# One layer of a hybrid encoder on 8 cores: high and low token rows in separate row groups, added at eviction, and turned by plain transposes

## Chip, cores and metric

One Trainium2 chip, 8 of its cores, one launch. Every core runs the same program on its own share of the tokens, with its own copy of all weights read from HBM; the cores don't wait for each other. The metric is the device time in microseconds of the slowest core. The lower, the better.

## What is computed

One inference step of one layer, for a prompt of 256 tokens and a sample of 64 (cut to what matters here):

```python
def mixer(x, ...):
    xn = rmsnorm(x, g_mix)
    (mq, mk, mv, mo, mi, mf, aq, ak, av, iq, ik, iw, cq, gt) = split_in(xn @ w_in)
    h, new_mstate = mlstm_scan(q, k, v, ig, lf, mstate)          # branch A
    branch_a = h * sigmoid(mo)
    branch_b = dsa_attention(rope(aq), rope(iq), iw, ...)        # branch B: top-k keys by an indexer
    branch_c = mem_attend(cq, mem_k, mem_v)                      # branch C: cross-attention
    proj = einsum('btnc,ncd->btnd', stack(branch_a, branch_b, branch_c), w_branch)
    merged = sum(sigmoid(gt) * proj, axis=2)
    return merged @ w_out, ...
h = x + mixer(x);  y = rmsnorm(h + conv_ffn(rmsnorm(h)))         # up-projection, conv of width 3, down-projection
```

All is float32. `D` is 2048, the up-projection is 2 x 5632 wide.

## The kernel before

Each core has 44 own token rows (`R`): 34 of the prompt and 10 of the sample, each with a halo of 2. What only own tokens need (queries, gates, branch projections, output, FFN) is computed for these 44 rows; what all tokens need (keys and values) for all 320 on every core.

**Precision.** fp32 products are made of fp32r products. A weight is split into a high part (ScalarE's cast, `split`, L836) and a low part (VectorE's subtraction, `split`, L1053, written over the raw weight). The own rows are split as well: the stationary of an own matmul has the 44 high parts and behind them the 44 low parts, 88 columns (`H2`). `own_unit` multiplies this stationary with the high weights and with the low weights, both into one PSUM bank, so that rows 0 to 43 hold the sum for the high parts and rows 44 to 87 that for the low parts. Their sum is the wanted result.

**Units and jobs.** The weights come as 588 units of 128 x 1024 floats (512 KB), in the order in which they are used. An own unit is two k-tiles of 512 columns: four matmuls. A ctx unit, for all tokens, is 16 matmuls. A job is a product of 512 columns: 8 units for an own job out of `x`, 4 for a branch projection (`br`), 22 for `down`. `mixed` puts a ctx unit between each few own units, so that the order up to unit 259 is cq/iq with the memory's keys and values, aq, g10 and g11 with ak and av, then pairs of own jobs (g9, g8, g4, g5, mq, g6, g7, mo, br2, g0 to g3) with the four jobs mk and mv, one ctx unit between the last unit of an own job and the first of the next. Behind unit 259 (mv1's last): br1, br0 (units 260 to 291), out (292 to 323), up (324 to 499), down (500 to 587).

**Banks.** `job_list` gives a ctx job three of the four banks, so the own jobs beside it all use bank 0. `begin` makes TensorE wait until the job that had the bank is evicted.

**The ring.** SyncE issues the transfer of unit u when the unit that had its slot is used. `places` gives the slots: ten (`NR`) from the start, ten more behind unit 259, where the x parts lie, and four late ones. From unit 269 on a transfer can so run up to 20 units ahead, later 15 to 19. ScalarE and VectorE split unit u + 4 in slot u (`LEAD`); there are five buffers of high parts (`NH`).

**The end of a job.** The instructions of an engine are in the order of the slots of `schedule`. In slot `j.last`, behind the split of unit `j.last + 4`, ScalarE evicts the 88 rows of the bank to `out_tokens` (`evict`, L868 or, with the RMS factor, L872). Two or three slots later TensorE turns them (`turn`, L625): per 128 features one matmul with `out_tokens` as stationary and a tall double identity `II` (88 x 44) as moving operand, which transposes and adds the high and low rows in one step. It is fp32 and runs as two passes, 8 in all. Then ScalarE or VectorE takes the turned tile (`take`). For aq and iq GpSimd first rotates the evicted rows (`rope_own`).

For ctx jobs the low parts of the 64 sample tokens go their own way already: ScalarE evicts them to `lo_rows` (called `sample_lo_rows` in the trace, L892), and VectorE adds them while it evicts the high ones (L1115). This addition is not an own job's.

The critical lines of SyncE and TensorE:

```python
            for j in range(NU):
                if BEFORE[j] is not None:
                    sp.wait_ge(s.w_used, BEFORE[j] + 1)
...
                for f in range(4):
                    last = mm(TB[:, f * w:f * w + w], gs[0:m, j.n % 2, f * P:f * P + P], both)
```

## Time and profile before

| | us |
|---|---|
| median of two runs | 1094.89 (1093.84, 1095.94) |
| the profiled execution, slowest core | 1095.23 |
| its span, core 7 | 1093.5 |
| spans of the eight cores | 1083.2 to 1093.5 |
| TensorE busy | 944.6 |
| VectorE busy | 876.0 |
| ScalarE busy | 733.1 |
| GpSimd busy | 104.1 |
| moved | 321.74 MB, mean 294 GB/s |

The span runs from the first to the last instruction of a core; the time of the execution has some 1.7 us around it. Busy times are sums over the whole span: a share says little about a kernel with stages, and TensorE's busy time has the modelled ends of pipelined matmuls in it. The mean granted clock of core 7 was 0.947 of full speed.

### The profile page before, as it was taken

To read this page: it belongs to the slowest core of one execution; us is meant where nothing else is said; L and a number is where in the kernel's file an instruction comes from. 1 tells how busy PE (TensorE), PEld (TensorE's weight loads), DVE (VectorE), ACT (ScalarE), POOL (GpSimd) and SP (SyncE) were. 2 spreads that over 40 slices of the span, in tenths; PEclk is the share of its full clock that TensorE was granted. 3 is DMA by queue.
4 is the path that set the end of the run, shared out by engine and by line. 5 is a ranking of instruction groups with operands and counts; after the bars stand their busy time and mean duration, and the time that the engine had idled before them with its cause. 6 is when DMAs were issued, how large, how long until landed. Compare 5 with 4: busy or idle time off the path is not lost.

```text
span 1093.5 us, 12726 instructions; the slowest of 8 cores (1083.2 to 1093.5 us)
## 1 busy us (share of the span) xinstructions
PE 944.6 (86%) x4385; PEld 657.6 (60%) x4385; DVE 876.0 (80%) x1082; ACT 733.1 (67%) x964; POOL 104.1 (10%) x110
## 2 busy tenths in 40 slices
PE   3798997999998999999999998787777877777776
PEld 1787775886666777677776564454444454444443
DVE  5898668666998787667767999888888988888776
ACT  2744456575666566557755777888788788866674
POOL 6556012240000000200000000000000000000000
PEclk9999998998998999899997998999988899989998
DMA  8897779896897899579999999999999999999993
GB/s 269 279 320 244 233 202 275 229 307 216 283 290 251 266 295 309 177 242 311 322 334 331 312 340 326 341 329 337 333 325 343 328 332 334 326 340 328 337 334 140
DMA packets 88711, 321.74 MB, mean 294 GB/s; under 512 B 10375, under 2 KB 10579, under 8 KB 88136
## 3 DMA queue, kind: packets, MB, share of 16 engines
q1 hardware_dynamic: 86200, 312.69, 87.9%
q0 software_dynamic: 2448, 8.25, 2.6%
q8 instruction: 35, 0.57, 0.2%
q14 instruction: 28, 0.23, 0.1%
HBM read 316.48 MB, written 4.42 MB: 293 GB/s over the span
## 4 chain that ended last, share of the span: by engine, by line
PE 46%; DMA 23%; DVE 21%; ACT 6%; issue 3%; SPq 1%; ACTq 0%; DVEq 0%
PE bank L521 45%; DMA w_raw<-in_w 14%; DVE w_lo L1053 10%; DMA w_raw_more<-in_w 5%; DMA w_raw_late<-in_w 4%; ACT w_hi L836 3%; DVE w_lo_more L1053 3%; ACT conv L924 1%; PE bank L524 1%; DVE score L1273 1%; DVE conv L1184 1%; DVE w_lo_late L1053 1%; DVE conv L1178 1%; DVE top L1271 1%; DVE score L1261 0%
## 5 line engine op out<-in xcount | busy, mean ns | idle before, releaser
L1053 DVE TENSOR_TENSOR w_lo<-w_raw,w_hi 128x1024 fp32r<-128x1024 f32 (+1 forms) x449 | 553.1, 1265 | 125.1 <-ACT w_hi L836 122.1
L836 ACT CAST w_hi<-w_raw 128x1024 fp32r<-128x1024 f32 (+1 forms) x449 | 456.1, 1044 | 179.7 <-PE bank L521 103.2
L521 PE MATMUL bank<-w_hi,h_parts 128*88 128x512 f32 x352 | 156.4, 444 | 57.6 <-DVE w_lo L1053 32.6
L521 PE MATMUL bank<-w_hi,x_own_parts 128*88 128x512 f32 x336 | 139.2, 414 | 22.2 <-DVE w_lo L1053 21.4
L521 PE MATMUL bank<-w_lo,x_own_parts 128*88 128x512 f32 x336 | 135.6, 404 | 0.0
L521 PEld LDWEIGHTS bank<-w_hi,h_parts 128*88 128x88 f32 x352 | 59.1, 168 | 117.9 <-DVE w_lo L1053 52.2
L1053 DVE TENSOR_TENSOR w_lo_more<-w_raw_more,w_hi 128x1024 fp32r<-128x1024 f32 x83 | 99.1, 1221 | 12.4 <-ACT w_hi L836 11.7
L521 PE MATMUL bank<-w_hi,y_parts 128*84 128x512 f32 x176 | 77.1, 438 | 23.1 <-DVE w_lo L1053 12.9
L836 ACT CAST w_hi<-w_raw_more 128x1024 fp32r<-128x1024 f32 x83 | 85.1, 1050 | 17.0 <-DMA w_raw_more<-in_w 14.9
L521 PEld LDWEIGHTS bank<-w_hi,x_own_parts 128*88 128x88 f32 x336 | 53.5, 159 | 52.1 <-DVE w_lo L1053 18.1
L521 PE MATMUL bank<-w_lo,h_parts 128*88 128x512 f32 x188 | 81.4, 433 | 0.0
L521 PE MATMUL bank<-w_hi,x_hi 128*128 128x512 f32 (+2 forms) x192 | 73.9, 385 | 5.2 <-DVE w_lo L1053 3.8
L1053 DVE TENSOR_TENSOR w_lo_late<-w_raw_late,w_hi 128x1024 fp32r<-128x1024 f32 x56 | 66.9, 1222 | 11.2 <-ACT w_hi L836 10.8
L521 PE MATMUL bank<-w_hi,x_lo 128*128 128x512 f32 (+2 forms) x192 | 71.7, 373 | 0.0
L521 PE MATMUL bank<-w_lo,x_hi 128*128 128x512 f32 (+2 forms) x192 | 71.5, 372 | 0.0
L836 ACT CAST w_hi<-w_raw_late 128x1024 fp32r<-128x1024 f32 x56 | 58.0, 1049 | 18.7 <-DMA w_raw_late<-in_w 17.8
L521 PEld LDWEIGHTS bank<-w_lo,x_own_parts 128*88 128x88 f32 x336 | 53.7, 160 | 21.2 <-issue 1.3
L521 PEld LDWEIGHTS bank<-w_hi,y_parts 128*84 128x84 f32 x176 | 27.9, 159 | 61.9 <-DVE w_lo L1053 30.7
L521 PEld LDWEIGHTS bank<-w_hi,x_hi 128*128 128x128 f32 x192 | 38.3, 199 | 15.1 <-DVE w_lo L1053 6.3
L521 PE MATMUL bank<-w_lo,y_parts 128*84 128x512 f32 x110 | 44.8, 407 | 0.0
L521 PE MATMUL bank<-mem_hi,w_hi 128*128 128x256 f32 x128 | 37.5, 293 | 8.3 <-DVE mem_lo L1064 6.0
L521 PEld LDWEIGHTS bank<-consts,out_tokens 88*128 88x128 f32 x296 | 38.4, 191 | 7.8 <-ACT out_tokens L868 3.4
(330 smaller groups left out, 1519.0 us busy)
## 6 DMA issues: line engine op xcount, KB each, us to landing
w_raw<-in_w SPq DMA_DIRECT2D x441, 512.0 KB, 9.0
w_raw_more<-in_w SPq DMA_DIRECT2D x83, 512.0 KB, 14.5
w_raw_late<-in_w SPq DMA_DIRECT2D x56, 512.0 KB, 17.0
w_raw<-in_w SPq DMA_DIRECT2D x8, 344.0 KB, 5.9
x_raw<-in_xT SPq DMA_DIRECT2D x2, 1280.0 KB, 11.1
mem_raw<-in_memT SPq DMA_DIRECT2D x4, 512.0 KB, 12.1
mem_kT<-in_cache_mem_kT POOLq DMA_DIRECT2D x1, 1024.0 KB, 9.8
cache_mem_v<-in_cache_mem_v POOLq DMA_DIRECT2D x1, 1024.0 KB, 14.1
```

Source lines behind the costliest of these rows:

```text
L521: return pe.matmul(out, lhsT, rhs, start=first, stop=last)
L524: return pe.transpose(out, in_, ident[0:in_.shape[0], 0:in_.shape[0]])
L836: act.copy(whi[:, u % NH, 0:FLOATS[u]], raw_of(u)).then_inc(s.w_hi, 1)
L924: act.activation(cb[:, j.i % 2, f, :], in_[:, f, HALO:R], ACT.Identity, bias=ccols[:, 3, k:k + 1], scale=ccols[:, 2, k:k + 1])
L1053: dve.tensor_tensor(lo_of(u), raw_of(u), f32(whi[:, u % NH, 0:FLOATS[u]]), ALU.subtract).then_inc(s.w_lo, 1)
L1178: own_.did(dve.scalar_tensor_tensor(c[:, f, :], u[:, f, 1:R - 1], ccols[:, 1, k0 + f:k0 + f + 1], c[:, f, :], ALU.mult, ALU.add))
L1184: last = dve.scalar_tensor_tensor(c[:, f, :], u[:, f, 0:R - 2], ccols[:, 0, k0 + f:k0 + f + 1], c[:, f, :], ALU.mult, ALU.add)
L1271: own_.did(dve.max(top8[0:H2, :], score[0:H2, :]))
L1273: own_.did(dve.match_replace(score[0:H2, :], top8[0:H2, :], score[0:H2, :], TAKEN))
```

## The change

For the jobs whose result is a plain sum of the two row groups (`SUMMED`: cq, mq, mo, g, aq, iq, br0, br1, br2; 33 of 63 own jobs) the low parts now stand from column 64 of the stationary on (`LO`), with zeros in columns 44 to 63. The stationary has 108 columns (`HL`), and the low rows come out on partitions 64 to 107. ScalarE evicts only these to `lo_rows` (with the RMS factor where there is one), then VectorE evicts the high rows to `out_tokens` and adds `lo_rows` in the same instruction. `out_tokens` has 44 rows then, and `turn` makes four plain transposes of them. GpSimd rotates 44 rows in place of 88. `rows_read` makes ScalarE wait until the last user of `lo_rows` has been read. out, up and down are as before. The wider stationaries take memory (x and the three branches), and the ring has nine slots in place of ten.

```diff
+LO = 64
+HL = LO + R
+SUMMED = ("cq", "mq", "mo", "g", "aq", "iq", "br0", "br1", "br2")
...
-NR, NH = 15-5, 5
+NR, NH = 9, 5
...
-        xo, xst = r("x_own", [KT, R]), r("x_own_parts", [KT, H2], F32R)
+        xo, xst = r("x_own", [KT, R]), r("x_own_parts", [KT, HL], F32R)
...
-        bst = [r(f"branch_parts{b}", [8, H2], F32R) for b in range(3)]
+        bst = [r(f"branch_parts{b}", [8, HL], F32R) for b in range(3)]
...
-        ROWS = [H2 if j.name != "down" else 2 * RF for j in OWN]
+        ROWS = [HL if j.name in SUMMED else H2 if j.name != "down" else 2 * RF for j in OWN]
+
+        def rows_read(eng, j):
+
+            before = max((i for i in JOBS if (i.name in SUMMED or i.kind == "ctx") and i.last < j.last), key=lambda i: i.last, default=None)
+            if before is not None:
+                eng.wait_ge(s.ctx_out if before.kind == "ctx" else s.evicted, before.n + 1)
...
+                if j.name in SUMMED:
+                    for f in range(4):
+                        last = turn_(TB[:, f * R:f * R + R], gs[0:R, j.n % 2, f * P:f * P + P])
+                    last.then_inc(s.turned, 1)
+                    return
...
+                    if j.name in SUMMED:
+                        rows_read(act, j)
+                        in_ = G[j.banks[0]][LO:HL, :]
+                        if j.name in INPUT:
+                            ins = act.copy(lo_rows[0:R, :], in_)
+                        else:
+                            act.wait_ge(s.inv, 1)
+                            ins = act.activation(lo_rows[0:R, :], in_, ACT.Identity, scale=v1[LO:HL, 2, :])
+                        ins.then_inc(s.lo_rows_out, 1)
+                        return
...
-                for n in range(2):
-                    last = dve.tensor_reduce(sqd[:, n * R:n * R + R], xsq[:, :, :].rearrange("p k t -> p t k"), AX.X, ALU.add)
-                last.then_inc(s.own_squares, 1)
+                own_.did(dve.tensor_reduce(sqd[:, 0:R], xsq[:, :, :].rearrange("p k t -> p t k"), AX.X, ALU.add))
+                own_.settle()
+                dve.tensor_copy(sqd[:, R:LO], sqd[:, 0:LO - R])
+                dve.tensor_copy(sqd[:, LO:HL], sqd[:, 0:R]).then_inc(s.own_squares, 1)
...
+                if j.name in SUMMED:
+
+                    if j.n >= 2:
+                        dve.wait_ge(s.turned, j.n - 1)
+                    dve.wait_ge(s.lo_rows_out, j.n + 1)
+                    out, in_ = gs[0:R, j.n % 2, :], G[j.banks[0]][0:R, :]
+                    scale = 1.0 if j.name in INPUT else v1[0:R, 2, :]
+                    dve.scalar_tensor_tensor(out, in_, scale, lo_rows[0:R, :], ALU.mult, ALU.add).then_inc(s.evicted, 1)
+                    return
...
             def caches(_):
 
                 pool.wait_ge(s.c_lo, CHD)
+                for b in range(2):
+                    pool.memset(f32(bst[b][:, :, R:LO]), 0.0).then_inc(s.gaps, 1)
...
+            pool.memset(f32(xst[:, :, R:LO]), 0.0).then_inc(s.gaps, 1)
+            pool.memset(f32(bst[2][:, :, R:LO]), 0.0).then_inc(s.gaps, 1)
```

On TensorE the order of the instructions stays; only what a turn is made of changes. On ScalarE each eviction keeps its place. VectorE gets a row per job. At the end of aq0, the job that holds bank 1 when ak is to begin, VectorE's rows before are (the two last are the splits of units 67, 68 and 69; 69 is one of ak's, with 688 floats):

```order
L1215 TENSOR_SCALAR c_probs<-c_probs,c_stats 44x512
L1083 TENSOR_TENSOR x_lo<-x_raw,x_hi 128x1024
L1084 TENSOR_TENSOR x_sample_parts<-x_raw,x_sample_parts 128x4x64
L1053 TENSOR_TENSOR w_lo<-w_raw,w_hi 128x1024 x2
L1053 TENSOR_TENSOR w_lo<-w_raw,w_hi 128x688
```

and now:

```order
L1251 TENSOR_SCALAR c_probs<-c_probs,c_stats 44x512
L1110 TENSOR_TENSOR x_lo<-x_raw,x_hi 128x1024
L1111 TENSOR_TENSOR x_sample_parts<-x_raw,x_sample_parts 128x4x64
L1079 TENSOR_TENSOR w_lo<-w_raw,w_hi 128x1024
L1141 SCALAR_TENSOR_TENSOR out_tokens<-bank,own_rms,sample_lo_rows 44x512
L1079 TENSOR_TENSOR w_lo<-w_raw,w_hi 128x1024
L1079 TENSOR_TENSOR w_lo<-w_raw,w_hi 128x688
```

The new eviction stands behind the split of unit 67, in front of that of unit 68.

In the selection (`MAX` and `MATCH_REPLACE` are one round of the top-k) VectorE's rows around the end of g8 are, before:

```order
L1273 MATCH_REPLACE score<-top_146,score 88x576
L1053 TENSOR_TENSOR w_lo<-w_raw,w_hi 128x1024 x3
L1271 MAX top_146<-score 88x8
L1273 MATCH_REPLACE score<-top_146,score 88x576
```

and now:

```order
L1309 MATCH_REPLACE score<-top_146,score 88x576
L1079 TENSOR_TENSOR w_lo<-w_raw,w_hi 128x1024
L1141 SCALAR_TENSOR_TENSOR out_tokens<-bank,own_rms,sample_lo_rows 44x512
L1079 TENSOR_TENSOR w_lo<-w_raw,w_hi 128x1024 x2
L1307 MAX top_146<-score 88x8
L1309 MATCH_REPLACE score<-top_146,score 88x576
```

One row more between three splits, at each of the four job ends in this stretch.

In the branch projections VectorE's rows at the end of a br1 job (`merged_part` and `merged` are the two merge steps of the job before) are, before:

```order
L1132 SCALAR_TENSOR_TENSOR merged_part<-gate_tanh,bank 128x176
L1135 TENSOR_TENSOR merged<-merged,merged_part 128x176
L1053 TENSOR_TENSOR w_lo_more<-w_raw_more,w_hi 128x1024 x4
L1132 SCALAR_TENSOR_TENSOR merged_part<-gate_tanh,bank 128x176
```

and now:

```order
L1168 SCALAR_TENSOR_TENSOR merged_part<-gate_tanh,bank 128x176
L1171 TENSOR_TENSOR merged<-merged,merged_part 128x176
L1079 TENSOR_TENSOR w_lo_more<-w_raw_more,w_hi 128x1024 x2
L1141 SCALAR_TENSOR_TENSOR out_tokens<-bank,sample_lo_rows 44x512
L1079 TENSOR_TENSOR w_lo_more<-w_raw_more,w_hi 128x1024 x2
L1168 SCALAR_TENSOR_TENSOR merged_part<-gate_tanh,bank 128x176
```

The addition stands in the middle of the four splits. With nine slots in the ring the transfers' waits move too: unit 294 waits for unit 280 where it waited for 274, and unit 295 for 281 where it waited for 280.

## Rows read from the trace of the kernel before

**Rows 1.** Busy time by stage (columns in its first line)

```profile
core 7: us, PE busy (x) PEld busy (x) DVE busy (x) ACT busy (x) POOL busy (x), PEclk, DMA share, GB/s
280.00:340.00 60.00, 55.19 (x255) 40.11 (x253) 57.84 (x75) 34.27 (x41) 0.00 (x0) 1.00 0.90 298
...
440.00:500.00 60.00, 57.67 (x283) 43.51 (x283) 40.18 (x37) 34.21 (x46) 6.92 (x3) 0.94 0.66 214
500.00:560.00 60.00, 59.59 (x275) 44.38 (x274) 46.12 (x40) 43.13 (x48) 0.00 (x0) 1.00 0.99 326
600.00:640.00 40.00, 37.49 (x181) 24.33 (x181) 39.02 (x51) 31.18 (x41) 1.13 (x2) 1.00 1.00 322
640.00:1060.00 420.00, 333.37 (x1334) 197.36 (x1334) 364.14 (x530) 328.61 (x440) 1.63 (x3) 0.93 1.00 333
```

**Rows 2.** Chain of waits, 340 to 500 us: start, us, what

```profile
343.90 18.67 PE bank L521 x82
...
450.48 0.99 PE bank L524 x6
...
455.64 44.27 PE bank L521 x232
```

**Rows 3.** Timeline of VectorE in the selection: start, us, engine, line, op

```profile
299.17 3.50 DVE L1053 TENSOR_TENSOR w_lo<-w_raw,w_hi 128x1024 fp32r<-128x1024 f32 x3
302.58 0.75 DVE L1271 MAX8 top<-score 88x8 f32<-88x576 f32 x1
```

**Rows 4.** Timeline of TensorE at an old turn

```profile
282.66 0.40 PE L521 MATMUL bank<-w_lo,x_own_parts 128*88 128x512 f32 x1
282.89 0.99 PE L521 MATMUL bank<-consts,out_tokens 88*128 88x44 f32 x8
...
283.99 0.40 PE L521 MATMUL bank<-w_lo,x_own_parts 128*88 128x512 f32 x1
```

**Rows 5.** Timeline of TensorE at four transposes of branch C

```profile
202.36 0.39 PE L521 MATMUL bank<-w_lo,x_own_parts 128*88 128x512 f32 x1
202.67 0.45 PE L524 MATMUL bank<-consts,c_probs 44*128 44x44 f32 x4
...
203.32 0.32 PE L521 MATMUL bank<-w_hi,x_lo 128*128 128x344 f32 x1
```

**Rows 6.** Timeline of TensorE, stationary of 128 columns

```profile
280.14 0.39 PE L521 MATMUL bank<-w_hi,x_hi 128*128 128x512 f32 x1
280.37 0.39 PE L521 MATMUL bank<-w_hi,x_lo 128*128 128x512 f32 x1
```

**Rows 7.** Durations of one tile's instructions, ns min/median/max: old eviction, low-row addition

```profile
L872 ACT ACTIVATE out_tokens<-bank,own_rms x21: 672/679/696, 53.9 to 560.6; 88x512 f32<-88x512 f32 x21
...
L1115 DVE SCALAR_TENSOR_TENSOR v_tokens<-bank,x_rms,sample_lo_rows x2: 742/742/743, 501.9 to 565.3; 64x512 f32<-64x512 f32 x2
```

**Rows 8.** Timeline of all engines at aq0's eviction

```profile
181.99 2.62 DVE L1053 TENSOR_TENSOR w_lo<-w_raw,w_hi 128x1024 fp32r<-128x1024 f32 x2
...
182.07 0.65 PE L521 MATMUL bank<-w_hi,x_hi 128*128 128x344 f32 x1 [1.42 <-ACT out_tokens L872]
```

**Rows 9.** Timeline of ScalarE at g10's eviction

```profile
225.72 1.05 ACT L836 CAST w_hi<-w_raw 128x1024 fp32r<-128x1024 f32 x1 [1.03 <-DMA w_raw<-in_w]
226.68 0.68 ACT L872 ACTIVATE out_tokens<-bank,own_rms 88x512 f32<-88x512 f32 x1
```

**Rows 10.** Timeline of ScalarE, evictions of g3 and out0

```profile
559.65 1.05 ACT L836 CAST w_hi<-w_raw 128x1024 fp32r<-128x1024 f32 x1 [0.89 <-DMA w_raw<-in_w]
...
634.44 0.57 ACT L868 COPY out_tokens<-bank 88x512 f32<-88x512 f32 x1
```

**Rows 11.** Timeline of SyncE's queue: start, us, transfers issued

```profile
606.31 12.34 SPq L491 DMA_DIRECT2D w_raw<-in_w  x10
```

**Rows 12.** Busy time around the decay factors (columns as in rows 1)

```profile
444.00:449.00 5.00, 5.00 (x12) 3.86 (x13) 4.00 (x4) 2.74 (x5) 0.00 (x0) 0.50 0.23 89
450.00:466.00 16.00, 16.00 (x99) 12.35 (x97) 11.25 (x9) 8.24 (x14) 6.92 (x3) 1.00 0.51 164
```

More of the change, by code:

```diff
@@ L292, in __init__ @@
             sem("ikeyT"), sem("ikey_lo"), sem("ikey"), sem("keysT"), sem("keys"), sem("iw_psum"))
-        self.iw, self.logits, self.logits_new, self.relu, self.score, self.scored = (
-            sem("iw"), sem("logits"), sem("logits_new"), sem("relu"), sem("score"), sem("scored"))
-        self.selected, self.k_roped, self.i_roped, self.q_scored, self.q_max, self.q_exp = (
-            sem("selected"), sem("k_roped"), sem("i_roped"), sem("q_scored"), sem("q_max"), sem("q_exp"))
+        self.iw, self.logits, self.logits_new, self.relu, self.score, self.lo_rows_out = (
+            sem("iw"), sem("logits"), sem("logits_new"), sem("relu"), sem("score"), sem("lo_rows_out"))
+        self.gaps, self.k_roped, self.i_roped, self.q_scored, self.q_max, self.q_exp = (
+            sem("gaps"), sem("k_roped"), sem("i_roped"), sem("q_scored"), sem("q_max"), sem("q_exp"))
         self.q_prob, self.q_turned, self.q_pT, self.q_valued, self.q_hi, self.q_lo = (
@@ L422, in layer @@
         acc, part = r("merged", [KT, R]), r("merged_part", [4, R])
-        gcols, consts = r("norm_gains", [4, KT]), r("consts", [2 * P + R + H2])
+        gcols, consts = r("norm_gains", [4, KT]), r("consts", [2 * P + R])
         ident, ones = consts[:, 0:P], consts[:, P:2 * P]
-        II, II2 = consts[0:H2, 2 * P:2 * P + R], consts[0:H2, 2 * P + R:2 * P + R + H2]
+        II = consts[0:H2, 2 * P:2 * P + R]
         II42 = r("combine_ffn", [RF])
@@ L429, in layer @@
         flags = r("flags", [2])
-        sqd = r("own_square_sum", [H2])
+        sqd = r("own_square_sum", [HL])
         v1, vm_, vx = r("own_rms", [3, 1]), r("mem_rms", [3, 2]), r("x_rms", [4, 3])
@@ L536, in begin @@
                     pe.wait_ge(s.x_st, 1)
+                    pe.wait_ge(s.gaps, 2)
+                if j.name == "br1" and j.i == 0:
+                    pe.wait_ge(s.gaps, 4)
                 if j.name == "br0" and j.i == 0:
@@ L546, in own_unit @@
                 st = {"out": mst, "up": x2st, "down": yst, "br0": bst[0], "br1": bst[1], "br2": bst[2]}.get(j.name, xst)
-                m = 2 * RF if j.name == "down" else H2
+                m = ROWS[j.n]
                 out = G[j.banks[0]][0:m, :]
@@ L599, in sums @@
                     pe.wait_ge(s.own_squares, 1)
-                    last = mm(M[0][0:H2, 0:1], sqd[:, :], one)
+                    last = mm(M[0][0:HL, 0:1], sqd[:, :], one)
                 elif i == 1:
@@ L613, in sums @@
                     pe.wait_ge(s.h_square, 1)
-                    last = mm(M[0][0:H2, 0:1], sqd[:, :], one)
+                    last = mm(M[0][0:H2, 0:1], sqd[:, 0:H2], one)
                 last.then_inc(s.summed, 1)
@@ L849, in rms @@
             def rms(i):
-                v, n = ((v1, H2), (vm_, P), (vr, P), (vx, P), (v2, H2), (vf, P))[i]
+                v, n = ((v1, HL), (vm_, P), (vr, P), (vx, P), (v2, H2), (vf, P))[i]
                 act.wait_ge(s.var, i + 1)
@@ L866, in evict @@
                     out, in_ = gs[0:m, j.n % 2, :], G[j.banks[0]][0:m, :]
-                    if j.name in ("out", "down") or j.name in INPUT:
+                    if j.name in ("out", "down"):
                         ins = act.copy(out, in_)
                     else:
-                        v = v2 if j.name == "up" else v1
-                        act.wait_ge(s.inv, 5 if j.name == "up" else 1)
-                        ins = act.activation(out, in_, ACT.Identity, scale=v[0:m, 2, :])
+                        act.wait_ge(s.inv, 5)
+                        ins = act.activation(out, in_, ACT.Identity, scale=v2[0:m, 2, :])
                     ins.then_inc(s.evicted, 1)
@@ L889, in evict @@
                         act.activation(out, in_, ACT.Identity, scale=vx[:, v, t:t + 1])
-                    act.wait_ge(s.ctx_out, j.n)
+                    rows_read(act, j)
                     last = act.activation(lo_rows[0:TS, 0:j.cols], row_block(j)[TS:P, :], ACT.Identity,
@@ L1086, in rms @@
             def rms(i):
-                v, n = ((v1, H2), (vm_, P), (vr, P), (vx, P), (v2, H2), (vf, P))[i]
-                total = (M[0][0:H2, 0:1], M[1][:, 0:2], M[2][:, 0:NMEM], M[1][:, 0:3], M[0][0:H2, 0:1], M[1][:, 0:RF])[i]
+                v, n = ((v1, HL), (vm_, P), (vr, P), (vx, P), (v2, H2), (vf, P))[i]
+                total = (M[0][0:HL, 0:1], M[1][:, 0:2], M[2][:, 0:NMEM], M[1][:, 0:3], M[0][0:H2, 0:1], M[1][:, 0:RF])[i]
                 dve.wait_ge(s.summed, i + 1)
@@ L1371, in _ @@
             dve.wait_ge(s.x_hi, 1)
-            lo_part(xst[:, :, R:H2], xg[:, :, :], xst[:, :, 0:R], s.x_st)
+            lo_part(xst[:, :, LO:HL], xg[:, :, :], xst[:, :, 0:R], s.x_st)
             for u in range(LEAD):
@@ L1432, in rope_own @@
                 pool.wait_ge(s.evicted, j.n + 1)
-                x = heads(gs[0:H2, j.n % 2, :], h)[:, :, 0:d // 4].rearrange("p h (e w) -> p h e w", e=2)
-                rotate(x, ropeo[0:H2, 0, at:at + w], ropeo[0:H2, 1, at:at + w], turned_part(H2, h, d, rot[0:H2, :]))
+                x = heads(gs[0:R, j.n % 2, :], h)[:, :, 0:d // 4].rearrange("p h (e w) -> p h e w", e=2)
+                rotate(x, ropeo[0:R, 0, at:at + w], ropeo[0:R, 1, at:at + w], turned_part(R, h, d, rot[0:R, :]))
                 pool.sem_inc(s.roped, 1)
@@ L1569, in shape_tables @@
     every = np.arange(T)
-    consts = np.zeros((P, 2 * P + R + H2), np.float32)
+    consts = np.zeros((P, 2 * P + R), np.float32)
     consts[:, 0:P] = np.eye(P)
@@ L1573, in shape_tables @@
     consts[0:H2, 2 * P:2 * P + R] = np.tile(np.eye(R), (2, 1))
-    consts[0:H2, 2 * P + R:] = np.tile(np.eye(R), (2, 2))
     own = np.zeros((3 * P, R2), np.float32)
```

6 lines of the change are left out of this document (3 added, 3 removed).

## The prediction

> **What bounds the kernel now.** I read the busy time by stage first, then the chain of waits, then single timelines. The reader should see three regimes in the stage table [rows 1]. Up to about 500 us the DMA share is under 1 (0.90 in the selection, 0.66 from 440 to 500 us), so transfers stop now and then because the ring of weight slots is full: something on the cores is the bound. From 500 us on the share is 0.99 to 1.00, until the last weights are in: the transfers are the bound, at 333 GB/s, that is 524,288 bytes / 333 GB/s = 1.57 us for each weight unit. In that regime nothing that the engines save comes back as time, unless it makes the transfers start earlier; the end of the kernel is the moment at which saturation begins, plus the units still to be brought, plus a fixed tail. So I add up shifts of that moment, and then holes that open in the saturated part.
>
> Before 500 us the chain of waits is on TensorE for most of the time; 16 pieces of it between 343.90 and 499.91 us are TensorE's, the first and the last of them shown [rows 2]. Between about 273 and 343 us it is VectorE: 57.84 us busy of 60 [rows 1]. There the top-k selection runs, 0.75 us for each maximum, between batches of three splits of 3.50 us [rows 3].
>
> The profiled execution took 1095.23 us (span 1093.5), 0.3 us above the median of 1094.89; I make the sum against the former.
>
> **The turn becomes cheaper on TensorE.** 33 of the 63 own jobs are of the changed kind (cq 2, iq 1, aq 2, g 12, mq 2, mo 2, br 12). The old turn is 8 passes (two for each of the four fp32 matmuls). From the last ordinary matmul before it, which starts at 282.66 us, to the second one behind it, at 283.99 us, is 1.33 us [rows 4]; two ordinary matmuls at the usual spacing of 0.23 us come off, and 0.87 us are left. The new turn has a twin in the trace: four transposes of 44 x 128 in the softmax of branch C. From 202.36 to 203.32 us is 0.96 us [rows 5], less 0.23 and less 0.16 (a matmul of 344 columns): 0.57 us. I take a saving of 0.30 us a turn, between 0 (if the transposes bring a pause) and 0.87.
> It is worth time only where TensorE is the bound and before saturation. By the chain these are the turns of cq0, cq1, iq, aq0, aq1, g10, g11, g5, mq0, mq1, g6, g7, mo0, mo1 and three of br2, 17 in all: 17 x 0.30 = **-5.1 us**. The other 16 lie in the VectorE stretch or behind transfers.
> The wider stationary (108 columns for 88) costs nothing: the matmuls on 128 columns start 0.23 us apart as well [rows 6], as those on 88 do.
>
> **The eviction now takes two engines.** ScalarE's part stays as long as it was (0.68 us for 512 columns [rows 7]), since its time does not hang on the rows. New is one VectorE instruction per job. Its nearest row is the same operation with the same kinds of operand on 64 rows, 0.74 us [rows 7]; on 44 rows I take 0.72. Bounds: 0.5 to 0.8. What it costs depends on who waits:
> (a) In the selection stretch VectorE is the bound, so each of the four evictions there (g9, g8, g4, g5) lies on the path: 4 x 0.72 = **+2.9 us** (0 if VectorE's gaps take it in, 3.2 at most).
> (b) aq0. The ctx job ak needs bank 1, which aq0 holds, and TensorE waits for that eviction: 1.42 us idle up to 182.07, when ScalarE has finished [rows 8]. In the new order VectorE first makes the split that starts at 181.99 (first of two, 1.3 us) and then evicts: 182.0 + 1.3 + 0.7 = 184.0 in place of 182.07. **+2.0 us** (0.8 to 2.6). GpSimd's rotation and the turn behind it start later by the same amount.
> (c) g10. ScalarE waits for a transfer, splits at 225.72, and evicts at 226.68 [rows 9]; g11 needs the same bank and TensorE waits. VectorE must now make the split that ScalarE hands over at 226.8 (1.27 us) and then evict: 228.8 in place of 227.4. **+1.4 us**.
> (d) In the stretches that TensorE bounds, one ctx unit of 16 matmuls (16 x 0.23 = 3.7 us) runs between the end of a job and the next one in its bank. The eviction now ends about 2.0 us after ScalarE's starts (split 1.25, add 0.72), where it was 0.68. It fits, at nothing. If that cover were gone, each of some ten jobs would lose up to 1.3 us. VectorE's new wait for ScalarE holds up only the splits behind it, and TensorE has up to four split units in hand.
> (e) The reuse of the one buffer of low rows adds a wait on ScalarE; the jobs lie four units or more apart, so nothing.
>
> **A slot less in the ring.** Where the ring goes from full to empty, one unit fewer has been banked: one transfer, 1.57 us. This happens twice. The first is around 220 us: ak's units are light (344 columns), so transfers that paused before come to be late, and before 225.72 ScalarE waits 1.03 us for one [rows 9]; what is late there is on the chain, through g10: **+1.6 us**. The second time is the start of saturation at about 500 us, where the end of the kernel hangs directly on how far ahead the transfers are: **+1.6 us**. Below: 0, if TensorE's saving empties the ring at another place. Above: if nine slots don't hold the queue full through the four g jobs between 500 and 563 us, up to a unit for each, 6.3.
>
> **Holes behind 563 us.** The last wide job ends at 563 us; ten more slots come free. The unit that lands at 559.65 is number 262 [rows 10], so the transfer of unit 295 would begin at 559.65 + 32 x 1.57 = 609.9. It may be issued when unit 280 is done, at 606.31 [rows 11]: 3.6 us to spare. With nine slots it is unit 294 that waits for unit 280, and it should begin at 608.3. Unit 280 comes later by the four br1 evictions on VectorE, which is the bound there (39.02 us busy of 40 [rows 1]): 606.3 + 4 x 0.72 = 609.2. With some 1.5 us from issue to first data (an estimate: the spare time with which the issues before it showed no hole) the hole is 2.4 us. Then the br0 evictions add 4 x 0.72: unit 313 waits for 299, done at 634.3 [rows 10] + 5.8 = 640.1, against 608.3 + 19 x 1.57 = 638.1 + 2.4 already lost: another 0.8. **+3.2 us** (0 to 6). Later TensorE and VectorE are faster than the transfers again, and a lead of 14 to 18 units for 15 to 19 costs nothing.
>
> The rest is off the path: two small memsets on GpSimd, one reduction and two copies in place of two reductions while VectorE waits for its first weights, 45 KB less of constants.
>
> **Sum.** -5.1 + 2.9 + 2.0 + 1.4 + 1.6 + 1.6 + 3.2 = +7.6 us, 1095.2 + 7.6 = 1102.8; by the median 1102.5. I say 1102, since most of the bounds reach further down than up.
>
> **A rule on the clock.** The granted clock was 0.50 between 444 and 449 us, behind a wait of TensorE for the decay factors, and 1.00 from 450 to 466 [rows 12], with three groups of six transposes in that stretch (the first of them in [rows 2]): transposes between matmuls did not bring the clock down. The Trainium skill (TensorE: Matmul & The Clock Gate, Part 4: PE-mode transpose) says that transposes do not count as activity in the way that matmuls do. By that rule the change, which puts 132 transposes for as many matmuls, could drop the clock; that is the third rival.
>
> **Rivals.**
> 1. Faster: the evictions hide and the ring's slot is not missed. Then only the turns remain, 1095.2 - 5.1 = 1090. For it: VectorE is busy for only 40.18 of 60 us from 440 to 500 [rows 1]. Against it: it is not idle where the evictions (a) fall. It decides if no wait of ScalarE for transfers at 223 us grows.
> 2. Slower, by a ring that runs dry: nine slots are too few between 500 and 563 us and in the hole behind. +6.3 in place of +1.6, and 6 in place of 3.2: 1102.8 + 4.7 + 2.8 = 1110. Against it: when unit 262 lands, TensorE is at unit 258, so that with ten slots 263 to 268 are issued and not landed; with nine that is one unit fewer and still five.
> 3. Slower, by the clock: longer waits at (b) and (c), or the transposes, halve the clock more often. At half clock 12 matmuls take 5.00 us [rows 12], 0.42 each where 0.23 is usual, so such a stretch costs 2.3 us; three to six new ones: 1102.8 + 7 to 14 = 1110 to 1117.
> 4. The change does not give what it says on TensorE: a turn of transposes costs 0.87 too. 1102.8 + 5.1 = 1108.
>
> **Chances.** Forecast (1097 to 1106) 0.50; rival 1, below 1095, 0.16, with 0.06 between; rival 2 0.12; rival 3 0.08; rival 4 0.08. The likeliest one's own range is 1097 to 1106. For 8 in 10 I take in most of rivals 1, 2 and 4: 1091 to 1112. A measurement of this kernel can tell about 2% from no change, 22 us; all cases but the far end of rival 3 lie within it: faster 0.02, same 0.94, slower 0.04.
>
> **What would show it.** Right: in the profile after, 132 transposes of 44 x 128 and turns of about 0.56 us; 33 VectorE additions of about 0.72 us; TensorE waits for VectorE at aq0 some 2 us longer; ScalarE's wait for transfers at about 225 us longer; saturation starts some 4 us later, at unit 269 for 270; the DMA share dips once between 606 and 616 us. Wrong: an end before 1095 with the selection stretch no longer than now; a DMA share under 0.97 between 500 and 563; the granted clock low in new places; TensorE waiting for evictions in the g and m jobs, by (d).

## The result and the profile after

The changed kernel takes 1103.76 us (median of 31 runs, 1101.20 to 1113.82), the kernel before 1094.74 us in 30 runs beside it. In some executions of either kernel a part of the cores has a lower granted clock and takes longer; the medians have these executions in them, every ratio leaves them out. The ratio is 1.0078, with a 95% interval from 1.0060 to 1.0095: 8.5 us slower. The forecast was 1102 us, with 1097 to 1106 as the likeliest cause's range. The number held. Two prices in it did not: a wait of TensorE for the rotation of aq1 was priced at nothing, and the hole in the transfers behind 563 us at about half of what it is.

The profiled execution is that of core 4, span 1102.1 us (the other seven 1097.1 to 1101.2). Busy time by stage in it, to be laid beside [rows 1]:

```profile
core 4: us, PE busy (x) PEld busy (x) DVE busy (x) ACT busy (x) POOL busy (x), PEclk, DMA share, GB/s
280.00:340.00 60.00, 51.47 (x221) 37.58 (x219) 59.11 (x74) 32.96 (x37) 0.00 (x0) 0.99 0.87 284
...
500.00:560.00 60.00, 57.47 (x245) 42.80 (x244) 46.51 (x42) 41.33 (x44) 0.00 (x0) 0.97 0.98 318
...
600.00:640.00 40.00, 34.16 (x140) 23.29 (x141) 38.42 (x51) 28.48 (x37) 1.14 (x2) 0.87 0.88 277
640.00:1060.00 420.00, 338.18 (x1346) 201.61 (x1345) 364.86 (x532) 326.47 (x439) 1.63 (x3) 0.92 1.00 332
```

In the selection VectorE is now nearly full on this core, 59.11 us of 60 (57.5 to 59.1 over the eight cores), where core 7 before had 57.84. From 600 to 640 us the DMA share is 0.88 where it was 1.00: 40 x 0.12 = 4.8 us in which nothing is brought. Over the eight cores the median rate in this stretch is 280 GB/s where it was 327.5, which is 40 x 47.5 / 333 = 5.7 us of transfers.

The GB/s of 20 us windows, added up from the start of the span, show when the loss arises. Against the kernel before, the mean core of this execution is 4.4 us of transfers behind at 500 us, 6.0 at 600, 11.7 at 640, and still 11.7 at 1060. The forecast without its hole was a lateness of 7.6 - 3.2 = 4.4 us at the start of saturation.

The durations of one tile's instructions (ns, min/median/max) answer to [rows 7]:

```profile
L533 PE MATMUL bank<-consts,out_tokens x132: 226/233/332, 58.6 to 630.8; 44*128 44x44 f32 x132
...
L1141 DVE SCALAR_TENSOR_TENSOR out_tokens<-bank,own_rms,sample_lo_rows x21: 733/736/739, 53.4 to 563.4; 44x512 f32<-44x512 f32 x21
L1141 DVE SCALAR_TENSOR_TENSOR out_tokens<-bank,sample_lo_rows x12: 673/675/679, 468.7 to 629.8; 44x512 f32<-44x512 f32 x12
```

There are 33 additions of 0.736 or 0.675 us, against the 0.72 of the forecast. TensorE's timeline at g9's turn answers to [rows 4] and [rows 5]:

```profile
283.71 0.39 PE L530 MATMUL bank<-w_lo,x_own_parts 128*108 128x512 f32 x1
284.04 0.44 PE L533 MATMUL bank<-consts,out_tokens 44*128 44x44 f32 x4
284.41 0.48 PE L530 MATMUL bank<-w_hi,x_own_parts 128*108 128x512 f32 x1
284.73 0.40 PE L530 MATMUL bank<-w_lo,x_own_parts 128*108 128x512 f32 x1
```

From 283.71 to 284.73 is 1.02 us; less two spacings of 0.23 it is 0.56 us where the old turn cost 0.87. The timelines at aq0 and at g10 answer to [rows 8] and [rows 9]:

```profile
178.40 1.22 DVE L1079 TENSOR_TENSOR w_lo<-w_raw,w_hi 128x1024 fp32r<-128x1024 f32 x1
...
179.54 0.73 DVE L1141 SCALAR_TENSOR_TENSOR out_tokens<-bank,own_rms,sample_lo_rows 44x512 f32<-44x512 f32 x1
...
180.33 0.66 PE L530 MATMUL bank<-w_hi,x_hi 128*128 128x344 f32 x1 [3.27 <-DVE out_tokens L1141]
...
227.59 0.68 ACT L888 ACTIVATE sample_lo_rows<-bank,own_rms 44x512 f32<-44x512 f32 x1
227.59 1.23 DVE L1079 TENSOR_TENSOR w_lo<-w_raw,w_hi 128x1024 fp32r<-128x1024 f32 x1 [0.22 <-ACT w_hi L853]
...
228.74 0.74 DVE L1141 SCALAR_TENSOR_TENSOR out_tokens<-bank,own_rms,sample_lo_rows 44x512 f32<-44x512 f32 x1
...
229.53 0.76 PE L530 MATMUL bank<-w_hi,x_own_parts 128*108 128x512 f32 x1 [2.19 <-DVE out_tokens L1141]
```

TensorE waits 3.27 us at aq0 where it waited 1.42: +1.85, with the split ahead of the addition, as (b) said. At g10 it is 1.94 us from the start of ScalarE's eviction to TensorE's next matmul, and again one split stands between the two halves. In the kernel before, on core 7, it was 0.73 us, from 226.68 [rows 9] to 227.41:

```profile
227.41 0.46 PE L521 MATMUL bank<-w_hi,x_own_parts 128*88 128x512 f32 x1 [0.78 <-ACT out_tokens L872]
```

So g10 costs 1.2 us by these rows. Point (d) held where it mattered: between 340 and 500 us no ordinary matmul waits for one of the new evictions (cores 4 and 5). Behind 500 us one does now and then (1.84 us at 531.39 on core 4), but there the transfers are the bound.

**A wait that the forecast did not have.** I then read the chain of waits of each core. Of the kernel before on core 5, from 196 us:

```profile
195.90 3.72 PE bank L521 x20
199.62 0.37 PE bank L524 x4
199.99 26.24 PE bank L521 x158
```

and of the changed kernel on core 5:

```profile
198.48 0.37 PE bank L533 x4
198.85 4.56 PE bank L530 x24
203.41 2.00 issue
205.41 0.43 PE bank L533 x4
205.85 12.66 PE bank L530 x62
...
218.53 6.63 DMA w_raw<-in_w
```

Where TensorE ran for 26 us without a stop, it now stands still for 2.00 us in front of four transposes. These are the turn of aq1. Every one of the eight cores has this wait, 1.98 to 2.03 us long. "Issue" names no releaser, so the reader has to look for who writes `out_tokens`: GpSimd, which rotates aq1's rows. The timeline of that engine, kernel before, core 5, with ScalarE's eviction ahead of it and TensorE's turn behind it:

```profile
200.06 0.68 ACT L872 ACTIVATE out_tokens<-bank,own_rms 88x512 f32<-88x512 f32 x1
...
200.82 0.46 POOL L1419 TENSOR_TENSOR rotating<-out_tokens,rope_own 88x128 f32<-88x128 f32 x1 [17.15 <-ACT out_tokens L872]
201.25 1.09 POOL L1420 TENSOR_TENSOR out_tokens<-out_tokens,rope_own 88x128 f32<-88x128 f32 x1
202.41 1.19 POOL L1422 TENSOR_TENSOR out_tokens<-out_tokens,rotating 88x64 f32<-88x64 f32 x1
203.57 0.32 POOL L1423 TENSOR_TENSOR out_tokens<-out_tokens,rotating 88x64 f32<-88x64 f32 x1
...
204.40 0.98 PE L521 MATMUL bank<-consts,out_tokens 88*128 88x44 f32 x8
```

Changed kernel, core 5, with the two halves of the eviction ahead of it:

```profile
199.01 0.69 ACT L888 ACTIVATE sample_lo_rows<-bank,own_rms 44x512 f32<-44x512 f32 x1
...
200.48 0.73 DVE L1141 SCALAR_TENSOR_TENSOR out_tokens<-bank,own_rms,sample_lo_rows 44x512 f32<-44x512 f32 x1
...
201.29 1.39 POOL L1455 TENSOR_TENSOR rotating<-out_tokens,rope_own 44x128 f32<-44x128 f32 x1 [17.95 <-DVE out_tokens L1141]
202.65 0.46 POOL L1456 TENSOR_TENSOR out_tokens<-out_tokens,rope_own 44x128 f32<-44x128 f32 x1
203.18 1.18 POOL L1458 TENSOR_TENSOR out_tokens<-out_tokens,rotating 44x64 f32<-44x64 f32 x1
204.32 0.94 POOL L1459 TENSOR_TENSOR out_tokens<-out_tokens,rotating 44x64 f32<-44x64 f32 x1
```

Before, ScalarE began the eviction at 200.06 and GpSimd was done at 203.89, 3.8 us later; TensorE came to the turn at 204.40, half a microsecond after that. Now it is 199.01 to 205.26, 6.3 us, and TensorE is there at 203.41. The half microsecond of cover is gone and 2.0 us are missing. Of the 2.4 us by which the rotation ends later, 1.5 are the later eviction (it begins 2.28 us behind ScalarE's start where it was 0.76) and 0.9 are the rotation itself, 3.97 us for 3.07. What follows is in the busy time of the same core, the kernel before first, then the changed one (columns as above):

```profile
206.00:215.00 9.00, 9.00 (x59) 8.34 (x59) 4.98 (x11) 5.46 (x8) 3.67 (x6) 1.00 0.90 293
```

```profile
206.00:215.00 9.00, 9.00 (x40) 8.57 (x41) 1.83 (x3) 2.81 (x5) 4.02 (x8) 0.64 0.49 151
```

Behind the wait the granted clock is at its lower level, 1.2 GHz (0.50 from 206 to 210 us), TensorE starts 40 matmuls where it started 59, the ring stays full, and the transfers stop for half the time. They are late a moment later: the chain of this core has 6.63 us of DMA at 218.53.

### The profile page after: what moved, and what is told of

It reads as the page before. It is cut to its first block, busy times and chain, and to the rows that moved or that the text cites. A ratio compares the mean times of both kernels' runs of the same rounds, so it can differ in the third digit from the quotient of the medians.

```text
span 1102.1 us, 12535 instructions; the slowest of 8 cores (1097.1 to 1102.1 us)
## 1 busy us (share of the span) xinstructions
PE 940.2 (85%) x4253; PEld 657.0 (60%) x4253; DVE 893.6 (81%) x1116; ACT 739.9 (67%) x964; POOL 103.0 (9%) x114
## 4 chain that ended last, share of the span: by engine, by line
PE 42%; DMA 28%; DVE 19%; ACT 6%; issue 4%; SPq 1%; ACTq 0%; DVEq 0%
PE bank L530 40%; DMA w_raw<-in_w 21%; DVE w_lo L1079 9%; DMA w_raw_more<-in_w 5%; ACT w_hi L853 3%; DVE w_lo_more L1079 2%; PE bank L533 2%; ACT conv L950 1%; DMA w_raw_late<-in_w 1%; DVE out_tokens L1141 1%; DVE score L1309 1%; DVE conv L1220 1%; DVE conv L1214 1%; DVE top L1307 1%; SPq L500 1%
## 5 line engine op out<-in xcount | busy, mean ns | idle before, releaser
L1079 DVE TENSOR_TENSOR w_lo<-w_raw,w_hi 128x1024 fp32r<-128x1024 f32 (+1 forms) x440 | 540.9, 1259 | 121.6 <-ACT w_hi L853 118.7
L853 ACT CAST w_hi<-w_raw 128x1024 fp32r<-128x1024 f32 (+1 forms) x440 | 448.1, 1043 | 177.9 <-PE bank L530 88.3
L530 PE MATMUL bank<-w_hi,h_parts 128*88 128x512 f32 x352 | 159.6, 453 | 51.5 <-DVE w_lo L1079 29.2
L530 PE MATMUL bank<-w_hi,x_own_parts 128*108 128x512 f32 x336 | 143.1, 426 | 31.3 <-DVE w_lo L1079 20.2
L530 PE MATMUL bank<-w_lo,x_own_parts 128*108 128x512 f32 x336 | 137.8, 410 | 0.0
L1079 DVE TENSOR_TENSOR w_lo_more<-w_raw_more,w_hi 128x1024 fp32r<-128x1024 f32 x88 | 104.6, 1221 | 11.8 <-ACT w_hi L853 11.2
L853 ACT CAST w_hi<-w_raw_more 128x1024 fp32r<-128x1024 f32 x88 | 90.5, 1046 | 26.2 <-DMA w_raw_more<-in_w 20.7
L530 PE MATMUL bank<-w_hi,y_parts 128*84 128x512 f32 x176 | 75.9, 431 | 27.4 <-DVE w_lo L1079 15.6
L530 PEld LDWEIGHTS bank<-w_hi,x_own_parts 128*108 128x108 f32 x336 | 60.4, 180 | 59.6 <-DVE w_lo L1079 16.2
L530 PEld LDWEIGHTS bank<-w_lo,x_own_parts 128*108 128x108 f32 x336 | 60.8, 181 | 16.5
L530 PEld LDWEIGHTS bank<-w_hi,y_parts 128*84 128x84 f32 x176 | 27.3, 155 | 67.4 <-DVE w_lo L1079 32.3
L530 PE MATMUL bank<-w_lo_more,h_parts 128*88 128x512 f32 x100 | 45.5, 455 | 0.0
L530 PE MATMUL bank<-w_hi,branch_parts 128*108 128x512 f32 x96 | 42.5, 443 | 0.5 <-DVE out_tokens L1141 0.5
```

Of the source, the lines that this page charges most:

```text
L530: return pe.matmul(out, lhsT, rhs, start=first, stop=last)
L853: act.copy(whi[:, u % NH, 0:FLOATS[u]], raw_of(u)).then_inc(s.w_hi, 1)
L1079: dve.tensor_tensor(lo_of(u), raw_of(u), f32(whi[:, u % NH, 0:FLOATS[u]]), ALU.subtract).then_inc(s.w_lo, 1)
```

## The experiments

The table gives stages by ScalarE's first eviction of mem_v's second half (V1), ak, av, mk's two (K0, K1), mv's second (V3) and up's first (U0), in us, each the median over eight cores of the profiled run (of e4, over cores 2 to 7). The stage from ak to av, 29.2 to 31.4 us in all of them, is left out.

| kernel | ratio, 95% interval | V1-ak | av-K0 | K0-V3 | V3-U0 |
|---|---|---|---|---|---|
| before | 1 | 65.6 | 80.0 | 223.6 | 119.3 |
| changed | 1.0078 (1.0060 to 1.0095) | 70.7 | 82.8 | 221.8 | 125.6 |
| e1 | 1.0055 (1.0032 to 1.0079) | 65.9 | 80.0 | 223.7 | 121.1 |
| e2 | 1.0064 (1.0041 to 1.0088) | 70.6 | 82.8 | 220.1 | 120.2 |
| e3 | 1.0045 (1.0030 to 1.0061) | 69.9 | 82.8 | 220.0 | 118.6 |
| e4 | 1.0032 (1.0005 to 1.0059) | 69.9 | 80.0 | 219.8 | 119.3 |
| e5 | 1.0063 (1.0042 to 1.0084) | 67.4 | 82.8 | 219.6 | 125.5 |
| e6 | 0.9951 (0.9931 to 0.9970) | 64.2 | 80.0 | 219.4 | 118.7 |
| e7 | 0.9969 (0.9956 to 0.9983) | 66.0 | 80.0 | 219.4 | 118.9 |
| e8 | 1.0143 (1.0119 to 1.0167) | 71.6 | 82.8 | 221.8 | 124.8 |
| e9 | 0.9981 (0.9968 to 0.9993) | 64.4 | 80.0 | 223.5 | 119.6 |
| e10 | 0.9984 (0.9970 to 0.9998) | 64.9 | 80.0 | 221.3 | 120.3 |
| e11 | 0.9975 (0.9962 to 0.9988) | 66.3 | 80.0 | 219.5 | 119.8 |
| e12 | 1.0036 (1.0021 to 1.0050) | 67.3 | 80.0 | 220.2 | 124.7 |

A thousandth is 1.1 us. The difference of two ratios is uncertain by 2 to 4 thousandths; a stage is read to some 0.5 us (an estimate). The ratio is from 4 to 31 runs of a kernel and the stages are from one of them, so the two need not agree.

**e1: the ring alone.** The kernel before, with one line changed:

```diff
-NR, NH = 15-5, 5
+NR, NH = 9, 5
```

> The kernel before with nine slots in place of ten, nothing else. Theory of the prediction: the ring alone costs one transfer (1.57 us) at about 220 us and one at the start of saturation, and opens no hole behind 563 us, since unit 280 is done 2.0 us before the transfer of unit 294 is due. +3.2 us against before, ratio 1.003, DMA share 1.00 from 600 to 640 us. Rival 1 (the slot is not missed): 0, ratio 1.000. Rival 2 (the ring alone makes the whole loss, the additions on VectorE nothing): +8.5 us, ratio 1.008, DMA share about 0.88 from 600 to 640 us as in the changed kernel.

1.0055 is 6.0 us, between the 1.003 of the forecast and the 1.008 of rival 2. The DMA share from 600 to 640 us is 1.00 (core 4), so the hole is not the ring's. In the stages nothing is lost up to V3 and 1.8 us behind it; the term of 1.6 us at 220 us is not there (65.9 for 65.6). The profiled run is the fastest of e1, 1095.07 us, and where the rest of the 6.0 us lies is open.

**e2: br1 and br0 as before.** The changed kernel, with these eight jobs in the old form:

```diff
-SUMMED = ("cq", "mq", "mo", "g", "aq", "iq", "br0", "br1", "br2")
+SUMMED = ('cq0', 'cq1', 'iq0', 'aq0', 'aq1', 'g10', 'g11', 'g9', 'g8', 'g4', 'g5', 'g6', 'g7', 'g0', 'g1', 'g2', 'g3', 'mq0', 'mq1', 'mo0', 'mo1', 'br2_0', 'br2_1', 'br2_2', 'br2_3')
+WIDE = ('br2',)
...
```

From here on `SUMMED` names single jobs, and the branches in `WIDE` have the stationary of 108 columns. The lines that read the two are left out.

> The changed kernel, with br1 and br0 (eight jobs behind 563 us) as before: 88 columns, evicted by ScalarE alone, turned by matmuls; still nine slots. The sum of the prediction has 3.2 us for the hole behind 563 us, and the trace of the changed kernel shows 4.8 us (12% of 40 us). If the additions on VectorE make it, it closes: 3.2 to 4.8 us less than the changed kernel, ratio to before 1.0035 to 1.005, DMA share 0.97 or more from 600 to 640 us. Rival (the hole is the ring's own): no difference to the changed kernel, ratio 1.008, share still about 0.88.

V3-U0 falls from 125.6 to 120.2 us, and the DMA share from 600 to 640 us is 0.98 on core 4:

```profile
600.00:640.00 40.00, 37.46 (x176) 23.60 (x176) 39.05 (x49) 32.22 (x42) 1.13 (x2) 1.00 0.98 318
```

The median rate of the cores in this stretch is 324 GB/s again. So the hole comes with the new form of these eight jobs. Their additions are what that form adds on VectorE, which is busy for 39.05 us of the 40; e2 takes back their stationaries and turns as well, so the additions are not tested by themselves. The ratio fell by 1.4 thousandths only, less than its uncertainty of some 3: what the hole costs the whole kernel is not measured by it.

**e3: ring of ten, only the jobs on x.** 21 jobs have the new form, no br. The memory for the tenth slot comes from the branches' narrower stationaries and from two small tiles that share theirs with others; e4, e6, e7 and e11 have the same layout, e10 the same with nine slots.

```diff
-SUMMED = ("cq", "mq", "mo", "g", "aq", "iq", "br0", "br1", "br2")
+SUMMED = ('cq0', 'cq1', 'iq0', 'aq0', 'aq1', 'g10', 'g11', 'g9', 'g8', 'g4', 'g5', 'g6', 'g7', 'g0', 'g1', 'g2', 'g3', 'mq0', 'mq1', 'mo0', 'mo1')
+WIDE = ()
...
-NR, NH = 9, 5
+NR, NH = 10, 5
...
```

> Ten slots; the 21 jobs out of x in the new form, all twelve br jobs in the old one. Theory: no ring loss, no hole; of the sum stay 2.9 (selection) + 2.0 (aq0) + 1.4 (g10) - 14 turns x 0.30 = +2.1 us against before, ratio 1.002. Rival (the additions hide before 500 us): -4.2 us, ratio 0.996.

**e4: the same without the six jobs that were priced as losses** (aq0, g10, g9, g8, g4, g5 evicted and turned in the old way, from 108 columns; 15 jobs new). Against e3:

```diff
-SUMMED = ('cq0', 'cq1', 'iq0', 'aq0', 'aq1', 'g10', 'g11', 'g9', 'g8', 'g4', 'g5', 'g6', 'g7', 'g0', 'g1', 'g2', 'g3', 'mq0', 'mq1', 'mo0', 'mo1')
+SUMMED = ('cq0', 'cq1', 'iq0', 'aq1', 'g11', 'g6', 'g7', 'g0', 'g1', 'g2', 'g3', 'mq0', 'mq1', 'mo0', 'mo1')
```

> As the one with the 21 x jobs, but the six whose addition was put on the path (g9, g8, g4, g5 in the selection, aq0, g10) are evicted in the old way (108 rows, one matmul turn). Theory: twelve cheaper turns are left that lie where TensorE is the bound (cq0, cq1, iq, aq1, g11, mq0, mq1, g6, g7, mo0, mo1; g5 not): 11 x 0.30 = -3.3 us against before, ratio 0.997. Rival (a cheaper turn gives nothing, since something else bounds those stretches too): 0, ratio 1.000.

Both were slower than I expected: 1.0045 for 1.002, and 1.0032 for 0.997. (One run of 1108.18 us lifts e4's ratio; the medians of the runs in that ratio, 1094.52 against 1092.52 us, give 1.0018.) In e4 every priced loss is undone, the selection is back at 80.0 us, K0-V3 is 3.8 us shorter, and still V1-ak is 69.9 for 65.6. So 4.3 us were lost there to something that my sum did not have, and it was not the ring, nor aq0, nor g10. That sent me to the chain of waits of the single cores, and to aq1. Its wait is in e3 and e4 too, 1.99 and 1.98 us on core 5.

**e5: the whole change, aq's turns two units later.**

```diff
-            late = 3 if j.name in ("aq", "iq") else ...
+            late = 5 if j.name == "aq" else 3 if j.name == "iq" else ...
```

> The changed kernel with one edit: the turns of aq0 and aq1 stand five units behind their job's last unit, not three. Theory A (found in the profile of the changed kernel, not in the prediction): aq1's turn is reached by TensorE before GpSimd has rotated the rows, since the eviction ends about 1 us later and GpSimd starts from it; TensorE stands idle for 2.0 us at 203.4 us and runs at a granted clock of 0.50 for about 5 us behind it, and together that is the 3 to 4.5 us by which the stage from mem_v's second eviction to ak's is longer. Then here the idle time is gone, the clock is 1.00 from 200 to 220 us, ak's eviction comes 3 to 4 us earlier than the 229.0 us of the changed kernel, and the ratio falls from 1.0078 to about 1.0045. Rival B: the stage is longer because of the additions at aq0 and g10 or because transfers are late; then ak stays at about 229 and the ratio at 1.0075 to 1.008. Rival C: the stage is shorter by 3 to 4 us but the start of saturation takes it back (ratio 1.007).

**e6: e4 with the same edit.**

> The kernel of e4 (ring of ten; additions only in the 15 jobs where they were expected to be covered) with the turns of aq0 and aq1 five units behind. Theory A: as above, ak's eviction from 227.8 to about 224.5 us, the ratio from 1.0032 to 0.999 or 1.000, with a selection stretch of 80 us and a saturation that starts at the time of the kernel before. Rival B: 1.003 as e4. Rival D: what TensorE saves in turns does come through to the end, ratio 0.997.

**e7: e4 with aq1 in the old form too** (no edit of `late`).

```diff
-SUMMED = ('cq0', 'cq1', 'iq0', 'aq1', 'g11', ...
+SUMMED = ('cq0', 'cq1', 'iq0', 'g11', ...
```

> The kernel of e4 with aq1 evicted, rotated and turned in the old way as well (one eviction of 108 rows by ScalarE, GpSimd's rotation straight behind it, four two-pass turns). Theory A: the wait for GpSimd is gone here too, by another way, ak's eviction at 224.5 to 225.5 us, the ratio 0.999 to 1.001. Rival B: as e4, 1.003. If moving the turn helps (e6) and this does not, the wait is not from the later start of the rotation.

e6 is the test. Its chain on core 5 has no wait any more in front of either turn:

```profile
199.23 0.37 PE bank L544 x4
199.60 9.80 PE bank L541 x60
209.40 0.37 PE bank L544 x4
209.77 15.74 PE bank L541 x90
```

and the busy time of that core from 206 us shows the upper clock level and transfers that go on:

```profile
206.00:215.00 9.00, 9.00 (x55) 7.97 (x54) 5.66 (x11) 6.40 (x9) 3.71 (x7) 1.00 0.97 272
```

V1-ak falls by 5.7 us against e4, the ratio from 1.0032 to 0.9951. GpSimd's rotation is as slow as in the changed kernel (202.04 to 206.04 us); nothing waits for it. e7 removes the same wait by the other way and gets 0.9969 and 66.0 us, 3.9 us less in V1-ak. These two edits share only this wait, so it is shown as the cause of the 4.3 us that were lost there. Of e6's 5.7 us, 1.2 come from the move itself (e9, below). e5 says the same of the stage in the whole change: V1-ak falls by 3.3 us, 2.1 without what the move brings by itself. Its ratio falls by 1.5 thousandths only, with an uncertainty of some 3, so what the wait costs the changed kernel in the end is not measured. Its chain on core 5 goes over to a transfer of 8.34 us at 213.86. So does e7's, with ten slots, for 9.62 us, and e6's does not, so whether rival C is part of it stays open.

**e8: each new turn's transposes made twice** (132 more).

```diff
-                    for f in range(4):
+                    for f in (0, 1, 2, 3, 0, 1, 2, 3):
```

> The changed kernel with the four transposes of each new turn made twice (132 more transposes of 44 x 128). This measures the price of the transposes and on how many turns the end hangs. Forecast's view: each costs 0.09 to 0.10 us, four 0.37 us; 17 turns lie where TensorE is the bound, so 17 x 0.37 = 6.3 us, ratio 1.0078 + 0.0058 = 1.0135. Rival E: transposes bring a pause of their own (1 us a turn): 1.023. Rival F: TensorE's time in turns is worth little, since the transfers or VectorE give the pace: 1.008 to 1.010.

Eight in a row take 0.62 us where four take 0.37, so four more cost 0.25, not 0.37:

```profile
362.61 0.69 PE L533 MATMUL bank<-consts,out_tokens 44*128 44x44 f32 x8
363.23 1.23 PE L530 MATMUL bank<-akT,a_qT 128*88 128x512 f32 x4
```

The ratio rose by 6.5 thousandths, 7.1 us, with an uncertainty of some 3; by the price just read, 17 turns give 4.2 us and all 33 give 8.3. The stages do not show it: V1-ak is 0.9 us longer, but from V1 to U0 the profiled run takes no longer than the changed kernel's. Rival E (a pause at each turn) is excluded; on how many turns the end hangs is not settled by this run.

**e9: the control, the kernel before with aq's turns later.** The edit of e5, on the kernel before.

> The kernel before (ring of ten, all turns old) with the turns of aq0 and aq1 five units behind their job. It is the control for e6: if the new place of the turns is worth something by itself, e6's gain is not the change's. Theory A: the wait for GpSimd did not exist here (TensorE had no idle time at aq1's turn), so this is 1.000, from 0.998 to 1.001, and e6's 0.995 is what the cheaper turns give once nothing is lost. Rival G: the move alone gives 0.995 to 0.997, and the cheaper turns give next to nothing.

0.9981, at the edge of what theory A gave: there was a small wait in the kernel before as well (its chain on core 2 has 1.10 us of issue ahead of aq0's turn), and the later place takes it away. So of e6's gain 1.9 thousandths are the move's and 3.0, or 3.3 us, what the change gives in the 15 jobs, each with an uncertainty of some 2. Eleven of e6's new turns lie on TensorE's path before saturation, and 11 x 0.31 = 3.4. The stages put 4.1 us of it into K0-V3, where ten new turns lie (3.1 us at 0.31), and only 0.2 into V1-ak. That it is the cheaper turns fits, then; no run separates them from the rest of the new form.

**e10: e6 with nine slots. e11: e6 with aq0 and g10 new. e12: e5 with g9, g8, g4, g5 old.**

> The kernel of e6 with nine slots in the ring for ten: what the slot is worth where everything else is covered. By the forecast's two terms (1.6 us at the start of saturation, 1.6 us at 220 us) and e1 (5.5 thousandths, 6.0 us with the hole behind 563 us): ratio 0.9951 + 0.003 to 0.0055 = 0.998 to 1.0006. Rival: a ring of nine that also stops transfers before 500 us costs more, 1.003.

> The kernel of e6 with aq0 and g10 in the new form too: the forecast's terms (b) and (c) by themselves, +2.0 and +1.4 us less two turns at 0.30, so +2.8 us: ratio 0.9951 + 0.0026 = 0.9977, and ak's eviction at 226.2 in place of 223.4 us. Rival H: the additions there are taken in by the wait for the transfer at about 223 us, which stands behind both: 0.9951 to 0.996. Rival I: more than the sum, over 0.9985, since a clock that falls during aq0's longer wait adds to it.

> The kernel of e5 (the whole change, ring of nine, aq's turns later) with g9, g8, g4 and g5 evicted the old way: term (a) by itself. By the forecast 2.9 us, less 0.3 for g5's turn: ratio 1.0063 - 0.0024 = 1.0039, the stage from av's eviction to mk's first at 80.0 us in place of 82.7. Rival J: the stage is 2.7 us shorter, but saturation with nine slots takes it back: 1.006.

All three ratios came out as expected, e11 and e12 within 0.3 thousandths, which is closer than they can be measured. The slot is worth 0.9984 - 0.9951 = 3.3 thousandths, 3.6 us. (b) and (c) together cost 2.4 thousandths, 2.6 us, and 2.1 us in V1-ak; ak's eviction is at 223.8 us (V1 itself came 1.9 us earlier than in e6), not at the 226.2 that I expected. (a) costs 1.0063 - 1.0036 = 2.7 thousandths, 3.0 us, and the selection stage is 80.0 for 82.8. Each of these differences is uncertain by 2 to 3 thousandths; the stages are the sharper reading.

## Why the prediction was right, and where not

- **The turns.** Said: 0.57 for 0.87 us. Read: 0.56. By e6 against e9, 3.3 us where eleven of them lie on the path (said 0.30 each, 3.3), with an uncertainty of some 2.5.
- **(a) The selection.** Said +2.9. The stage is 2.8 us longer in every kernel that has these additions and in none that has not; e12: 3.0.
- **(b), (c).** Said +2.0 and +1.4. Read at aq0 +1.85 and at g10 +1.2; e11 has both at 2.6, less two cheaper turns, against 2.8.
- **The ring.** Said 1.6 + 1.6. e10: 3.6 us, e1: 6.0, both uncertain by some 2.6. The size is near e10's and just under the lower end of e1's interval (3.5 us); the place of the first half did not hold, since little or nothing is lost at 220 us in e1 (+0.3 us) or e10 (+0.7).
- **Holes behind 563 us.** Said +3.2. The DMA share shows 4.8 us against none, the rate of the eight cores 5.7, and e2 against the changed kernel gives 5.4 us in the stage. Right in its place, and e2 bears out the eight jobs; too small, with 3.2 us for 4.8 to 5.7. One reason for care was open to me: 606.31 [rows 11] is the latest such issue of all cores of the kernel before, the others are at 595.7 to 602.3 us. On core 4 it was at 600.58, and in the changed kernel at 608.50. The second part is also added up wrongly: 640.1 + 1.5 against 638.1 + 2.4 is 1.1 us, not 0.8. The kernel before and the changed one, core 4:

```profile
600.58 12.38 SPq L491 DMA_DIRECT2D w_raw<-in_w  x10
```

```profile
608.50 13.96 SPq L500 DMA_DIRECT2D w_raw<-in_w  x9
```

- **The step that failed** is the sentence under (b) that "GpSimd's rotation and the turn behind it start later by the same amount", which had no price, and its absence for aq1. I had asked of every eviction who needs its bank next, and in (d) found one ctx unit of cover. For aq and iq the eviction has a second reader, the rotation, and TensorE comes to the turn three units later whatever happens. For aq1 that cover was 0.5 us and the delay 2.4. "By the same amount" was too little as well, as the rotation itself took 0.9 us longer. By the later turns it cost 3.3 us of the stage in the changed kernel (e5) and 5.7 in e4 (e6), in both 1.2 less if the move's own gain is taken off (e9), and 3.9 by e7. Part of it was what rival 3 describes, a wait that halves the clock: a low clock in a new place was named as a sign of being wrong, and it came, from 206 to 212 us.
- **Why the number held all the same.** In part by luck. Each term at what it measured alone gives losses of 3.0 for (a), 2.6 for (b) and (c), 3.6 for the slot, 4.8 for the hole and 1.6 (by the ratios) for aq1's wait, 15.6 us. (a) to (c) already have the turns of g5, aq0 and g10 in them, so the gain left is 14 x 0.31 = 4.3, of which eleven turns are borne out by e6 and e9. That is 11.3 us against 8.5 measured and 7.6 forecast: the missing wait and the larger hole stand in it, and losses one behind another may overlap. The 2.8 us between are within the uncertainty of five differences. Two readings say that the loss may be nearer to 11 us: the mean span of the eight cores in the profiled executions grew by 11.8 us (1087.8 to 1099.6), the slowest core's by only 8.6; and the kernel before had medians of 1092.8 to 1093.6 us beside the experiments, less than the 1094.74 beside the changed one.
- **Rival 1** (evictions hide) fell with e12 and e11, **rival 2** (the ring runs dry, 1110) with the DMA share of 0.98 from 500 to 560 us (0.94 on core 1, 0.98 or more on the others), **rival 4** with the 0.56 us. Of **rival 3** the clock behind a new wait came true, at aq1; the transposes as its cause did not (e8).

e6 beats both kernels: 1088.02 us in its runs against 1092.99 beside it, 0.9951. It keeps the change in the 15 jobs where neither VectorE nor a waiting bank pays for it, keeps ten slots, and moves two turns.
